# Eight hand-over orders from the latent queries to the router, and a rotary part of the scores in two products

**Profile.** How to read it: one execution, slowest core, us unless ns; L and a number is a source line. 1 busy time by engine, 2 the same in 40 slices (tenths; PEclk the granted TensorE clock), 3 DMA queues, 4 the chain that set the end, 5 groups by cost and what they waited for, 6 DMA issues and landing times.

```text
span 690.3 us, 8960 instructions; the slowest of 8 cores (681.2 to 690.3 us)
## 1 busy us (share of the span) xinstructions
PE 647.1 (94%) x3264; PEld 512.7 (74%) x3264; DVE 594.6 (86%) x1011; ACT 451.7 (65%) x572; POOL 31.4 (5%) x19
## 2 busy tenths in 40 slices
PE   3999998999988979999999999999999999999995
PEld 3999765888776746666677878777788778777783
DVE  1798478699877855999989999999999989899996
ACT  2437666433458575545689988989667777677774
POOL 1000000000000001661000000000000000000000
PEclk9999999999999999999999999999999999999999
DMA  8999985200219979899999999989999999999992
GB/s 242 335 337 330 332 268 189 78 0 1 73 51 306 334 264 295 292 305 336 336 340 330 337 308 302 338 301 331 274 338 344 348 339 329 339 345 348 344 330 101
DMA packets 28634, 191.01 MB, mean 277 GB/s; under 512 B 3336, under 2 KB 3592, under 8 KB 6960
## 3 DMA queue, kind: packets, MB, share of 16 engines
q1 hardware_dynamic: 27728, 187.31, 80.7%
q10 hardware_dynamic: 864, 3.15, 1.7%
HBM read 189.92 MB, written 0.52 MB: 276 GB/s over the span
## 4 chain that ended last, share of the span: by engine, by line
PE 54%; DVE 23%; DMA 16%; ACT 4%; issue 1%; SPq 0%; DVEq 0%; ACTq 0%
DVE rest_part L415 14%; PE ps L532 9%; PE ps L527 9%; PE ps L528 9%; DMA ring<-vtab 8%; PE ps L540 8%; PE ps L591 5%; PE ps L559 4%; PE ps L560 3%; PE ps L561 3%; DMA ring<-wfront 3%; ACT hi_part L910 2%; DMA xtok<-xtok 2%; PE ps L567 2%; DVE hot L1571 2%; DVE hot L1569 1%
## 5 line engine op out<-in xcount | busy, mean ns | idle before, releaser
L415 DVE TENSOR_TENSOR rest_part<-ring,hi_part 128x1024 fp32r<-128x1024 f32 x264 | 309.0, 1219 | 48.3 <-ACT hi_part L910 47.5
L910 ACT ACTIVATE hi_part<-ring 128x1024 fp32r<-128x1024 f32 x276 | 275.9, 1056 | 100.0 <-DMA ring<-vtab 51.0
L527 PE MATMUL ps<-hi_part,a_hi 128*128 128x512 f32 x256 | 103.4, 404 | 3.6 <-ACT hi_part L910 2.3
L528 PE MATMUL ps<-hi_part,a_lo 128*128 128x512 f32 x256 | 100.1, 391 | 0.0
L527 PE MATMUL ps<-hi_part,x_hi 128*128 128x512 f32 x232 | 97.6, 421 | 1.9 <-DVE x_lo L1460 1.9
L528 PE MATMUL ps<-hi_part,x_lo 128*128 128x512 f32 x232 | 90.6, 390 | 0.0
L532 PE MATMUL ps<-rest_part,a_hi 128*128 128x512 f32 x256 | 80.7, 396 | 0.2
L532 PE MATMUL ps<-rest_part,x_hi 128*128 128x512 f32 x232 | 71.6, 390 | 0.0
L1218 DVE SCALAR_TENSOR_TENSOR conv<-u,vec,conv 128x128 f32<-128x128 f32 x240 | 65.3, 344 | 0.0
L527 PEld LDWEIGHTS ps<-hi_part,a_hi 128*128 128x128 f32 x256 | 48.1, 188 | 15.4 <-issue 2.3
L532 PEld LDWEIGHTS ps<-rest_part,a_hi 128*128 128x128 f32 x256 | 46.9, 188 | 14.6 <-DVE rest_part L415 5.0
(11 more groups left out here) (257 smaller groups left out, 965.6 us busy)
## 6 DMA issues: line engine op xcount, KB each, us to landing
ring<-utab SPq DMA_DIRECT2D x64, 1024.0 KB, 7.4
ring<-vtab SPq DMA_DIRECT2D x64, 1024.0 KB, 10.3
ring<-wfront SPq DMA_DIRECT2D x35, 1024.0 KB, 10.0
xall<-xall SPq DMA_DIRECT2D x8, 512.0 KB, 20.3
xtok<-xtok ACTq DMA_DIRECT2D x5, 512.0 KB, 11.7
xtok<-xtok SPq DMA_DIRECT2D x3, 512.0 KB, 22.0
wkv<-wkv SPq DMA_DIRECT2D x1, 1280.0 KB, 20.5
wq<-wq SPq DMA_DIRECT2D x1, 1024.0 KB, 18.1
```

Of the source, the lines that this page charges most:

```text
L415: eng.tensor_tensor(rest_part[place], ring[place], hi_place(q), ALU.subtract).then_inc(S["lo_" + lo_engine(q)], 1)
L527: mm(to, x_h, hi[:, k, :], start=first, stop=False)
L528: mm(to, x_l, hi[:, k, :], start=False, stop=False)
L910: fn(hi_place(q), ring[:, s % RING, q % 2], ACT.Copy).then_inc(S["hi_ready"], 1)
```

**Timings so far.**

| what | value |
|---|---|
| time, median of 3 runs | 692.47 us (691.95 to 703.48) |
| the profiled execution: its own time, its span on the slowest core | 692.25 us, 690.3 us |
| busy in the span: PE, DVE, ACT | 94%, 86%, 65% |
| DMA | 191.01 MB, mean 277 GB/s |
| chain that ended last, by engine | PE 54%, DVE 23%, DMA 16%, ACT 4% |
| line 540, PE, weight chunks 128x512 with unrounded operands | 112 matmuls, 50.3 us |
| line 415, DVE, rests of 128x1024 | 264, 1219 ns each |
| line 910, ACT, high parts of 128x1024 | 276, 1056 ns each |

**Reference program.**

```python
n = rms_norm(x, norm_mix_g); z = n @ w_in
glu_a, glu_b, q_c, c_kv, k_rope, gate_c, gate_m = split(z)
# convolution branch
u = glu_a * sigmoid(glu_b)
y = depthwise_causal_conv(u, width=31) + dw_b
y_conv = silu(layer_norm(y, ln_g, ln_b)) @ w_pw
# latent attention, 8 heads, 128 plain + 64 rotary features, latent 256
q = rms_norm(q_c) @ w_q_up;  kv = rms_norm(c_kv) @ w_kv_up
q = concat(q_nope, rope(q_rope)); k = concat(k_nope, rope(k_rope))
s = einsum("bqhd,bkhd->bhqk", q, k) * scale          # masked by chunks of 64
y_mla = einsum("bhqk,bkhd->bqhd", softmax(s), v) @ w_o
h = x + (sigmoid(gate_c + b0) * y_conv + sigmoid(gate_m + b1) * y_mla) @ w_out
# experts: product-key router (top 16), then u and v tables of 16384 x 1024
out = rms_norm(h + peer(rms_norm(h)))
```

**Change tried.** Eight orders of work are changed, and one computation. The computation: the rotary queries and keys are transposed in duplicate (64 features twice, 128 rows), so that the high parts can stand in rows 0 to 63 and, for the queries, the rest in rows 64 to 127. One product over 128 rows then gives hi·hi + lo·hi, and a second over 80 rows gives hi·lo with the 16 mask rows; before there were three products over 80 rows. The rest is subtracted straight from PSUM.

The orders: the first half slot's load goes from ACT's queue to SP's; the rounding and the rests of one gate's weights go behind the latent queries and keys; two of DVE's convolution taps go from head 1 to heads 2 and 4; the rounding of the first mlaout pieces goes ahead of the reading of gate 3; the layer norm's mean goes ahead of the last head's transposes; the layer norm's variance, root and scaling go ahead of the second group of values and of weight pieces; the rests of `out` and of the router are regrouped; and the residual's two additions go ahead of all router rests, with its own rests between them.

```diff
-HEAD_TAPS = (2, 8, 2, 8, 2, 8)
+HEAD_TAPS = (4, 9, 2, 9, 2, 8)
...
     job(("gate", 1), [0], "act", S_GATE + 3)
     for g in range(2):
-        job(("qrot", g), [1 + g], "act")
+        job(("qrot", g), [1 + g], "dve")
...
             job(("ckvT", m, g), [2 * m + g], "dve")
     for g in range(2):
-        job(("krot", g), [4 + g], "act")
+        job(("krot", g), [4 + g], "dve")
...
     scores(1)
     for h in range(HEADS):
+        if h == HEADS - 1:
+            job(("lnmean",), [1], "dve")
         job(("probsT", h), [4, 5], "dve")
         if h == HEADS - 2:
             job(("gate", 3), [0], "act", S_GATE + 7)
         if h == HEADS - 1:
-            job(("lnmean",), [1], "dve")
             job(("vup", 0), [2], "dve")
         if h + 2 < HEADS:
             scores(h + 2)
         if h % 2:
             for m in range(LC):
                 job(("attend", h // 2, m), [6 + m], "act")
+    job(("lnvar",), [0], "dve")
     job(("vup", 1), [3], "dve")
-    job(("lnvar",), [0], "dve")
...
-    qext_lo = at("qext_lo", [EXT, HEADS, P], 56, f32r)
+    q_late = at("q_late", [EXT, HEADS, P], 56, f32r)
...
-    kext_hi = at("kext_hi", [EXT, T], 70, f32r)
+    k_early = at("k_early", [2 * ROPE, T], 70, f32r)
...
-    qext_hi = at("qext_hi", [EXT, HEADS, P], 86, f32r)
+    q_early = at("q_early", [2 * ROPE, HEADS, P], 86, f32r)
...
-    kext_lo = at("kext_lo", [EXT, T], 124, f32r)
+    k_late = at("k_late", [EXT, T], 124, f32r)
...
-    qrot = at("qrot", [P, HEADS, ROPE], 213)
+    qrot = at("qrot", [P, HEADS, 2, ROPE], 213)
     selT = at("selT", [P, 4, P], 215, f16)
-    krot = at("krot", [P, KT, ROPE], 215)
+    krot = at("krot", [P, KT, 2, ROPE], 207)
...
         load(xown[:, half:KC], d["xown"][:, half:KC], S["xown_in"][1])
+        load(first[:, 0:SPLIT], d["wfront"][0, :, 0:SPLIT], S["first_in"])
         load(first[:, SPLIT:2 * SPLIT], d["wfront"][0, :, SPLIT:2 * SPLIT], S["slot_in"][0])
...
             wait_banks(pe, "qrot", g)
-            turned(1 + g, [qrot[:, 4 * g + h, :] for h in range(4)])
+            turned(1 + g, [flat(qrot[:, 4 * g + h]) for h in range(4)])
...
 
+        pe.wait_ge(S["q_late_ready"], 2)
         for m in range(LC):
...
             wait_banks(pe, "krot", g)
-            turned(4 + g, [krot[:, t, :] for t in range(4 * g, 4 * g + 4)])
+            turned(4 + g, [flat(krot[:, t]) for t in range(4 * g, 4 * g + 4)])
...
                     three(to, qlatT_hi[:, m, h, :], qlatT_lo[:, m, h, :], ckvT_hi[:, m, cols], ckvT_lo[:, m, cols], m == 0, False)
-                last = three(to, qext_hi[:, h, :], qext_lo[:, h, :], kext_hi[:, cols], kext_lo[:, cols], False, True)
+                mm(to, q_early[:, h, :], k_early[:, cols], start=False, stop=False)
+                last = mm(to, q_late[:, h, :], k_late[:, cols], start=False, stop=True)
...
                 wait_read(pe, "ckvT", m, g)
-        pe.wait_ge(S["ext_lo_ready"], 2)
+        pe.wait_ge(S["q_late_ready"], 3)
+        pe.wait_ge(S["k_late_ready"], 1)
+        pe.wait_ge(S["ext_lo_ready"], 4)
         scores(0)
         scores(1)
         for h in range(HEADS):
+            if h == HEADS - 1:
+                wait_banks(pe, "lnmean")
+                pe.wait_ge(S["lnsum_ready"], 1)
+                done(mm(ps[:, 1, 0:P], ones, lnsum[:, 0, :], start=True, stop=True))
             wait_banks(pe, "probsT", h)
             pe.wait_ge(S["p_ready"], h + 1)
             for t in range(KT):
@@ -708,9 +718,6 @@
             if h == HEADS - 2:
                 gate(3, 0)
             if h == HEADS - 1:
-                wait_banks(pe, "lnmean")
-                pe.wait_ge(S["lnsum_ready"], 1)
-                done(mm(ps[:, 1, 0:P], ones, lnsum[:, 0, :], start=True, stop=True))
                 value_up(0)
             if h + 2 < HEADS:
                 scores(h + 2)
@@ -726,10 +733,10 @@
                                      probsT_lo[:, t, :], t == 0, t == KT - 1)
                     done(last)
 
-        value_up(1)
         wait_banks(pe, "lnvar")
         pe.wait_ge(S["lnsum_ready"], 2)
         done(mm(ps[:, 0, 0:P], ones, lnsum[:, 1, :], start=True, stop=True))
+        value_up(1)
         wait_banks(pe, "mlaout", 0)
         for g in range(2):
...
-        sc.dma_start(ring[:, 0].rearrange("p a b -> p (a b)")[:, 0:SPLIT],
-                     d["wfront"][0, :, 0:SPLIT]).then_inc(S["first_in"], 16)
...
             read_out(fn(flat(qT[:, 4 * g:4 * g + 4, :]), ps[:, 5 + g, :], ACT.Copy), "qup", g)
         gate(1, 0)
-        round_panel(S_GATE + 4)
         for g in range(2):
             wait_job(sc, "qrot", g)
-            read_out(fn(flat(qext[0:ROPE, 4 * g:4 * g + 4, :]), ps[0:ROPE, 1 + g, :], ACT.Copy), "qrot", g)
+            fn(flat(q_early[:, 4 * g:4 * g + 4, :]), ps[:, 1 + g, :], ACT.Copy).then_inc(S["q_early_ready"], 1)
+            fn(flat(q_late[0:ROPE, 4 * g:4 * g + 4, :]), ps[0:ROPE, 1 + g, :], ACT.Copy).then_inc(S["q_late_ready"], 1)
         for m in range(LC):
             for g in range(2):
                 wait_job(sc, "absorb", m, g)
@@ -970,18 +975,17 @@
                 fn(flat(qlatT_hi[:, m, 4 * g:4 * g + 4, :]), ps[:, 3 + 2 * m + g, :], ACT.Copy,
                    scale=col(C_KG + m)).then_inc(S["hi_parts"], 1)
 
-        wait_read(sc, "qrot", 1)
+        round_panel(S_GATE + 4)
         sc.wait_ge(S["mask_in"], 32)
-        fn(flat(qext_hi[:]), flat(qext[:]), ACT.Copy).then_inc(S["ext_hi_ready"], 1)
+        fn(flat(q_late[ROPE:EXT]), flat(qext[ROPE:EXT]), ACT.Copy).then_inc(S["q_late_ready"], 1)
+        fn(k_late[ROPE:EXT, :], kext[ROPE:EXT, :], ACT.Copy).then_inc(S["k_late_ready"], 1)
         for m in range(LC):
...
             wait_job(sc, "krot", g)
-            read_out(fn(kext[0:ROPE, g * HALF:(g + 1) * HALF], ps[0:ROPE, 4 + g, :], ACT.Copy), "krot", g)
-        wait_read(sc, "krot", 1)
-        fn(kext_hi[:], kext[:], ACT.Copy).then_inc(S["ext_hi_ready"], 1)
+            fn(k_early[:, g * HALF:(g + 1) * HALF], ps[:, 4 + g, :], ACT.Copy).then_inc(S["k_early_ready"], 1)
         sc.wait_ge(S["ckv_ready"], KT)
...
                ACT.Copy).then_inc(S["hi_parts"], 1)
             if h == HEADS - 2:
+                round_pieces(2 * S_MLAOUT, 2 * S_MLAOUT + 3)
                 gate(3, 0)
-                round_pieces(2 * S_MLAOUT, 2 * S_MLAOUT + 3)
             if h == HEADS - 1:
-                values_rounded(0)
                 sc.wait_ge(S["centred"], 1)
                 fn(flat(lnsq[:]), flat(conv[:]), ACT.Square).then_inc(S["lnsq_ready"], 1)
+                values_rounded(0)
             if h + 2 < HEADS:
                 softmax(h + 2)
             if h % 2:
@@ -1030,14 +1034,14 @@
                     wait_job(sc, "attend", h // 2, m)
                     read_out(fn(flat(olatT[:, m, h - 1:h + 1, :]), ps[:, 6 + m, 0:2 * P], ACT.Copy,
                                 scale=vec[:, V_KG + m:V_KG + m + 1]), "attend", h // 2, m)
-        round_pieces(2 * S_MLAOUT + 3, 2 * S_MLAOUT + 5)
+        root("lnvar_ready", 1, "lnrstd_ready", own_rs[:, 0:P])
         values_rounded(1)
-        root("lnvar_ready", 1, "lnrstd_ready", own_rs[:, 0:P])
-        round_pieces(2 * S_MLAOUT + 5, 2 * S_MLAOUT + 8)
+        round_pieces(2 * S_MLAOUT + 3, 2 * S_MLAOUT + 6)
         sc.wait_ge(S["ln_ready"], 1)
         silu(0, KC)
         sc.wait_ge(S["silu_ready"], 1)
         fn(y_hi[:], conv[:], ACT.Copy).then_inc(S["y_hi_ready"], 1)
+        round_pieces(2 * S_MLAOUT + 6, 2 * S_MLAOUT + 8)
 
...
+        def twice(ap):
+
+            return ap.unsqueeze(2).to_broadcast([P, HEADS, 2, RH])
...
-        link(dv.tensor_tensor(halves(krot)[0], t1, t2, ALU.subtract))
+        link(dv.tensor_tensor(krot[:, :, :, 0:RH], twice(t1), twice(t2), ALU.subtract))
         dv.tensor_tensor(t1, one, sin, ALU.mult)
         link(dv.tensor_tensor(t2, two, cos, ALU.mult))
-        dv.tensor_tensor(halves(krot)[1], t1, t2, ALU.add).then_inc(S["krot_ready"], 1)
+        dv.tensor_tensor(krot[:, :, :, RH:ROPE], twice(t1), twice(t2), ALU.add).then_inc(S["krot_ready"], 1)
         wait_job(v, "qrope")
 
         one, two = halves(ps[:, 7, :].rearrange("p (h r) -> p h r", r=ROPE))
@@ -1322,26 +1330,34 @@
         t1, t2 = (turn[:, k, :].rearrange("p (n r) -> p n r", r=RH) for k in range(2))
         dv.tensor_tensor(t1, one, cos, ALU.mult)
         link(dv.tensor_tensor(t2, two, sin, ALU.mult))
-        link(dv.tensor_tensor(halves(qrot)[0], t1, t2, ALU.subtract))
+        link(dv.tensor_tensor(qrot[:, :, :, 0:RH], twice(t1), twice(t2), ALU.subtract))
         dv.tensor_tensor(t1, one, sin, ALU.mult)
         read_out(dv.tensor_tensor(t2, two, cos, ALU.mult), "qrope")
         wait_read(v, "qrope")
-        dv.tensor_tensor(halves(qrot)[1], t1, t2, ALU.add).then_inc(S["qrot_ready"], 1)
-        rests(2 * S_GATE + 8)
+        dv.tensor_tensor(qrot[:, :, :, RH:ROPE], twice(t1), twice(t2), ALU.add).then_inc(S["qrot_ready"], 1)
         taps(5)
 
+        for g in range(2):
+            v.wait_ge(S["q_early_ready"], g + 1)
```

(57 more changed lines are left out.)

**Forecast.** Up to the router no single engine was taken to set the pace: PE nearly full, interrupted by short hand-over waits. Terms of -3.5, -2, -3.5, -1 and -2.5 us sum to -12.5, from 692.5 to 680 us, range 674 to 688.

**After the run.** New time over old: 0.9918, so faster.

The changed kernel takes 687.18 us (median of 6 runs, 685.67 to 688.48); against before the ratio is 0.9918, with a 95% interval of 0.9904 to 0.9931. That is 5.7 us less (692.47 x 0.0082), where 12.5 us were forecast.

A forecast was written before the change was run, and what follows sets the result against it.

The forecast's parts named there:

- Ahead of the scores: Before the scores: moving a gate's rounding back removes most of PE's 2.90 us wait and slow gate matmuls; -3.5 us.
- The heads: In the heads: 16 fewer products free 3.8 us of PE, half counted because DVE is busy; -2 us.
- The last head: At the last head: rounding during gate 3 removes PE's 2.81 us wait and some slow-clock matmuls; -3.5 us.
- The layer norm's variance: Layer norm: earlier variance removes PE's 1.57 us y_lo wait, mostly swallowed by a wait for weights; -1 us.
- The residual: After the weights wait: residual no longer behind router rests, removing one rest and part of a serial chain; -2.5 us.
- The tables: Router and tables keep their work; their loads start and end earlier by the whole sum, so no change here.

The follow-up runs named there:

- the back part alone: Kernel before with only the orders from the last head's rounding and the layer norm's mean to the residual changed; 686.39 us at full clock, ratio 0.9813.

**Why the prediction was right in direction and wrong in size.**

The change was forecast to take 12.5 us off (692.5 to 680 us) and took 5.7 us off (ratio 0.9918). The main cause of what it gained is two hand-over orders behind the heads. Rounding the next weights before, and not after, the last gate's results, so that the last head's probabilities are rounded at once, took 3.5 us off (16.4 to 12.9 us from the layer norm's first sum to the second group of values, mean of eight cores). Adding the residual ahead of the router's weight rests took 3.9 us off (28.8 to 24.9 us from the merge's transposes to the router's second group). On the slowest core before and the slowest after, which set the time, the two stretches gave 3.7 and 1.4 us. With the orders from the last head on alone, the kernel took 686.39 us at full clock where the kernel before took 693.72 beside it, 7.3 us less, so nothing of the gain needs the packed products or the orders ahead of the scores. What was forecast of those was not there.

**Ahead of the scores: forecast -3.5 us, measured +1.7 us in the mean of the cores, -0.3 us from the slowest core to the slowest. This is the first step that failed.** It counted the wait that the move takes away and not the one that it makes. The rests of the gate's weights went behind all of DVE's latent work, but PE needs them in the middle of the gate: it waits there 2.38 us, and the granted clock behind the wait is 0.51, the 1.2 GHz level. So one wait stands for the other: from the transposes of the rotary queries to the scores it took 18.5 us before and 18.3 after, in the mean.

The 1.7 us lie ahead of that. These transposes start at 101.8 us in place of 100.0, and PE waits for them 0.7 to 1.7 us, before at most 0.7. The four doubled rotary writes cost DVE 1.1 us, which is the 1 us that the forecast had as their cost. DVE also came to its rotary work 0.7 us later (95.1 against 94.3), which no run here explains.

Also, the row of one core, the slowest, was taken for all. Before, ACT began to round the gate's weights when their slot had landed, and the scores followed. These are the chains of waits before on core 0, whose scores start at 115.2 us, and on the slowest core, where they start at 120.4:

```profile
88.35 10.79 DMA ring<-wfront
99.14 0.02 issue
99.16 1.07 ACT hi_part L910
```

```profile
90.01 12.73 DMA ring<-wfront
102.74 0.02 issue
102.76 1.07 ACT hi_part L910
```

After, the fixed order puts the scores at 117.8 to 121.0 on all. With the rests moved ahead of the latent keys' rests, into a stretch in which DVE only waits for ACT, the way from the rotary queries to the scores took 14.6 us on three of four full-clock cores, and 16.2 on the fourth, in place of 18.3. The gain that was forecast existed, but not in the order that the change chose.

The Trainium skill, "TensorE: Matmul & The Clock Gate", section "What's actually happening", says that the array's clock falls back from 2.4 to 1.2 GHz when it idles; the trace agrees, 0.51 behind the 2.38 us wait, and 0.50 behind the 2.90 us wait before (from 111.6 to 114.0 us).

**The heads: forecast -2 us, measured -0.2 us. The second step that failed.** The prediction read that DVE was busy 39.40 of 40 us, and then booked half of PE's saving all the same. With the 16 products gone, PE's work fell from 39.78 to 37.04 us per 40, DVE's stayed at 39.41, and the heads took 63.3 us against 63.5. With a third product put back they took 63.8. That PE was also nearly full was no sign that it was a limit: on cores at 0.81 of the clock, where it is one, the same third product cost 2.9 us.

The Trainium skill, "TensorE: Matmul & The Clock Gate", section "Back-to-back issue gap", gives the time from one isolated matmul to the next by its columns alone. The trace agrees that the rows contracted do not count: in the heads 0.23 us pass in the median from a product over 128 rows to the next, and as many from one over 80 rows.

**The last head: forecast -3.5 us, measured -3.5 us.** Right, with the reason: the wait of 2.81 us fell to 0.59, and the slow products behind it went. With that order undone, on cores at 0.81, the stretch took 18.2 to 19.5 us in place of 16.2.

**The layer norm's variance: forecast -1 us, measured +0.3 us.** Right that removing the 1.57 us wait for y_lo would bring little. The reason was another than the wait for weights behind it, to which the forecast put it down: the later weight pieces' rounding now stands behind the activation on ACT, and PE waits for it 1.89 us in mlaout and again runs at half clock (211 to 213 us). The wait changed its place before the weights could swallow anything.

**The residual: forecast -2.5 us, measured -3.9 us in the mean and -1.4 us from the slowest core to the slowest.** Mechanism right, size too small in the mean: besides the router's rests in front of the second addition, it takes away the waits for x_lo (1.9 us) and for mT_lo (1.7 us), as the rests of `out` are regrouped too. Alone this order took 3.5 us off the whole kernel (691.35 us, before 694.8 beside it).

**The tables: forecast 0, measured +2.6 us in the mean. The third step that failed.** The prediction had the whole sum reach the end, as the tables keep their work. From the first hot tile of the tables to the end a core took 333.9 us before and 336.5 after, with the same work. Before, the cores reached that mark between 348.2 and 355.4 us; after, seven of eight between 346.5 and 348.8. From 470 to 520 us a core moved 305 to 329 GB/s after, in the mean 315, and 322 before. That would fit cores that now stream their tables closer together, and the experiments' traces bear it out only in part: with the last head's rounding undone the cores reached the mark within 4 us and took 338.4, with the residual's order alone within 18 us and took 335.1, but with the back part alone within 16 us and took 336.6. No run spread them on purpose, so the cause stays open. On the slowest core the loss is 1.2 us (334.9 to 336.1).

**What to carry to other kernels.**

A rest or a rounding that is moved back has a consumer; look where that consumer's own order wants it before booking the wait that went away. Read a mark on all cores and not on the slowest alone: what differs between cores by 5 us follows a load, and a fixed order may cost the early cores what it saves the late ones. A saving on an engine counts only as far as the other engine in the stretch has idle time there; with DVE at 39.4 of 40, count next to nothing.

**What the runs showed of the hardware that I had not expected.**

TensorE's granted clock has a level between the two: in the experiments, cores ran long stretches at 0.81, between 1.2 and 2.4 GHz, and 512-column products then started every 0.26 us in place of 0.23. It took cores in pairs: with the third product put back, cores 6 and 7 had a mean of 0.99 and cores 4 and 5, of the same die, 0.95. The Trainium skill, "TensorE: Matmul & The Clock Gate", section "Seeing it yourself", describes a current limiter that takes a whole die to 13/16 (0.8125) once three of its cores are dense; the level agrees, but the pairs do not fit a whole die, and here the measurement decides. What trips it no run here shows. It turns the order of limits around: a change that is worth nothing at full clock (the packed products) is worth 2.9 us there.
